# FFN 1's last projection as seven block products in two sweeps

**Trace summary.** How to read it: one execution, slowest core, us unless ns; L and a number is a source line. 1 busy time by engine, 2 the same in 40 slices (tenths; PEclk the granted TensorE clock), 3 DMA queues, 4 the chain that set the end, 5 groups by cost and what they waited for, 6 DMA issues and landing times.

```text
span 1628.6 us, 20633 instructions
## 1 busy us (share of the span) xinstructions
PE 1601.9 (98%) x7892; PEld 1317.6 (81%) x7892; DVE 931.5 (57%) x1311; ACT 626.4 (38%) x826; POOL 188.0 (12%) x121
## 2 busy tenths in 40 slices
PE   6999999999999999999999999999999999999998
PEld 5888788788887888888888877778788888888887
DVE  5579554458897644445323777777355555556233
ACT  5433453242235533334223523353534433334223
POOL 1110033110002011011000001320123110111000
PEclk9999999999999999999999999999999999999999
DMA  9332123118653233332223243222123333333221
GB/s 330 92 113 94 53 77 104 53 52 285 207 182 106 57 95 103 103 88 92 104 103 103 60 125 91 83 78 78 53 78 103 93 101 103 99 83 103 104 103 52
DMA packets 189159, 170.46 MB, mean 105 GB/s; under 512 B 9544, under 2 KB 176805, under 8 KB 189093
## 3 DMA queue, kind: packets, MB, share of 16 engines
q1 hardware_dynamic: 171168, 150.16, 30.0%
q10 hardware_dynamic: 16948, 16.89, 3.2%
q0 software_dynamic: 976, 2.51, 0.5%
HBM read 165.54 MB, written 2.10 MB: 103 GB/s over the span
## 4 chain that ended last, share of the span: by engine, by line
PE 92%; DVE 3%; ACT 2%; DMA 2%; issue 1%; SPq 0%; ACTq 0%; DVEq 0%
PE bank L1378 21%; PE bank L1380 20%; PE bank L1379 20%; PE bank L1393 7%; PE bank L1395 7%; PE bank L1394 7%; PE bank L1480 1%; PE bank L2011 1%; PE bank L1723 1%; PE bank L1386 1%; DMA w_raw<-in_w_in 1%; DVE w_lo L2068 1%; PE bank L1388 1%; PE bank L1387 1%; PE bank L1996 1%; DMA work<-in_ada_w 1%
## 5 line engine op out<-in xcount | busy, mean ns | idle before, releaser
L1378 PE MATMUL bank<-h_hi,w_hi 128*128 128x512 f32 (+1 forms) x1424 | 556.8, 391 | 2.8 <-DVE w_lo L2068 2.0
L1380 PE MATMUL bank<-h_hi,w_lo 128*128 128x512 f32 (+1 forms) x1424 | 548.7, 385 | 0.0
L1379 PE MATMUL bank<-h_lo,w_hi 128*128 128x512 f32 (+1 forms) x1424 | 548.0, 385 | 0.0
L2068 DVE TENSOR_TENSOR w_lo<-w_raw,w_hi 128x2048 fp32r<-128x2048 f32 x112 | 256.6, 2291 | 263.7 <-ACT w_hi L762 263.0
L762 ACT ACTIVATE w_hi<-w_raw 128x2048 fp32r<-128x2048 f32 x129 | 246.3, 1909 | 262.2 <-PE bank L1395 180.3
L1378 PEld LDWEIGHTS bank<-h_hi,w_hi 128*128 128x128 f32 x1424 | 267.6, 188 | 72.2 <-issue 16.1
L1380 PEld LDWEIGHTS bank<-h_hi,w_lo 128*128 128x128 f32 x1424 | 267.8, 188 | 54.2
L1379 PEld LDWEIGHTS bank<-h_lo,w_hi 128*128 128x128 f32 x1424 | 268.0, 188 | 52.1 <-issue 1.0
L1393 PE MATMUL bank<-w_hi,y_hi 128*128 128x512 f32 x352 | 137.8, 391 | 0.0
L1395 PE MATMUL bank<-w_lo,y_hi 128*128 128x512 f32 x352 | 137.0, 389 | 0.0
L1394 PE MATMUL bank<-w_hi,y_lo 128*128 128x512 f32 x352 | 137.0, 389 | 0.0
(11 more groups left out here) (310 smaller groups left out, 1892.4 us busy)
## 6 DMA issues: line engine op xcount, KB each, us to landing
w_raw<-in_w_in SPq DMA_DIRECT2D x94, 512.0 KB, 4.5
w_raw<-in_ffn_w_up SPq DMA_DIRECT2D x44, 512.0 KB, 5.0
w_raw<-in_w_up SPq DMA_DIRECT2D x44, 512.0 KB, 4.6
work<-in_ada_w ACTq DMA_DIRECT2D x16, 1024.0 KB, 7.8
w_raw<-in_ffn_w_down SPq DMA_DIRECT2D x22, 512.0 KB, 4.0
w_raw<-in_w_down SPq DMA_DIRECT2D x22, 512.0 KB, 3.7
work<-in_ada_w SPq DMA_DIRECT2D x8, 1024.0 KB, 12.6
w_raw<-in_w_o SPq DMA_DIRECT2D x8, 512.0 KB, 4.4
```

The lines of the kernel that those rows point to most:

```text
L1378: pe.matmul(dst, w_hi[s][:, at:at + n], hi, start=first, stop=False, skip_group_check=onto)
L1379: pe.matmul(dst, w_hi[s][:, at:at + n], lo, start=False, stop=False, skip_group_check=onto)
L1380: return pe.matmul(dst, w_lo[s][:, at:at + n], hi, start=False, stop=last, skip_group_check=onto)
L2068: dve.tensor_tensor(w_lo[u % 2][:, :], raw[u % 2][:, :], w_hi[u % 2][:, :].bitcast(FP32), ALU.subtract)\
```

**Old kernel.**

| what | value |
|---|---|
| time, median of 3 runs | 1629.94 us (1627.71 to 1634.13) |
| profiled execution, its span | 1628.6 us |
| PE busy | 1601.9 us, 98% |
| DVE busy | 931.5 us, 57% |
| ACT busy | 626.4 us, 38% |
| POOL busy | 188.0 us, 12% |
| one operation of the convolutions ahead (DVE, L2669, 128 x 511) | 742 ns |
| one low part of a unit of weights (DVE, L2068, 128 x 2048) | 2291 ns |
| one product of hidden tiles (POOL, L714, 128 x 512) | 1298 ns |
| a transfer of w_down, 512 KB, from issue to landing | 4.0 us (median) |
| chain that ended last | PE 92%, DVE 3%, ACT 2%, DMA 2% |

**Reference program.**

```python
def conv_ffn(h, w_up, dw_w, w_down):
    u = causal_dwconv(h @ w_up, dw_w)
    a, v = jnp.split(u, 2, axis=-1)
    return (jax.nn.silu(a) * v) @ w_down

# in first_block
        h = rms_norm(x, cm_pre_g[l]) * (1.0 + sc_c) + sh_c
        y = conv_ffn(h, ffn_w_up[l], ffn_dw_w[l], ffn_w_down[l])
        x = x + g_c * rms_norm(y, cm_post_g[l])
```

**Modification.** The projection is cut into 2 x 2 x 2 blocks: token halves (256), hidden halves (even and odd tiles) and column halves (512). The eight products of blocks become seven products of sums of blocks. The first sweep over the 11 pairs of hidden tiles makes four products (24 matmuls per unit), the second sweep three (18 matmuls per unit); there are 22 units in place of 11. VectorE sums the weights (`weight_sums`) and GpSimd the hidden tiles (`hidden_sums`), both on float32 data before it is taken apart. Between the sweeps ScalarE copies four banks and VectorE combines banks (`aside`, `between`). The weights are read twice (a unit of the first sweep leaves out one block), into four slots. The last two units are interleaved, and `rows_turned` for the first half stands behind the projection, no longer inside its last unit.

```diff
+        PAIR = FT // 2
+        BEFORE = {"1": 0, "2": 1}
+        DOWN = U["down1"]
+        def place(u):
+            g = u - DOWN
+            return g % 4 if 0 <= g < FT else u % 2
         def loaded_at(u):
-            return 32 * (u // 2 + 1) + (16 if u >= IFA and (u - IFA) % 2 == 0 else 0)
+            return sum(48 if v == IFA else 32 for v in range(u + 1) if place(v) == place(u))
+        raw_at = [raw[0], raw[1], area(FT * S + 4 * S, UNIT), area(FT * S, UNIT)]
+        def stage(j):
+            return area(FT * S + 10 * S + j % 2 * S, S)
+        def pair_of(j):
+            return area(j * 2 * S, 2 * S)
+        def parts_at(y, h, g):
+            flat = lambda a: a.rearrange("p a b -> p (a b)")
+            if g < 2 or g >= FT - 2:
+                return flat(y[:, 2 * (g % 2):2 * (g % 2) + 2, :])
+            k = 2 * ((g - 2) % 4)
+            return flat(h[:, k:k + 2, :])
+        def down_weights(w, h, g):
+            if g == FT - 2:
+                return h[:, 4:8, :].rearrange("p a b -> p (a b)")
+            return w[(DOWN + g) % 2][:, :]
+        QUAD = S // 2
+        FIRST = ((0, 0, 0), (3, 3, 5), (2, 1, 1), (1, 2, 4))
+        SECOND = ((1, 1, 0), (0, 2, 1), (2, 0, 4))
...
+            def down_rows(w_down):
+                for g in range(FT):
+                    u, dst, r = DOWN + g, raw_at[g % 4], g % PAIR * 2 * P
+                    if g < 2:
+                        before(u)
+                    elif g < 4:
+                        sp.wait_ge(sem("hid"), FT + 1)
+                    else:
+                        sp.wait_ge(parted[u % 2], u // 2 - 1)
+                    put(u, dst[:, 0:D], w_down[r:r + P, :])
+                    if g < PAIR:
+                        put(u, dst[:, D:D + S], w_down[r + P:r + 2 * P, S:2 * S])
+                    else:
+                        put(u, dst[:, D:2 * D], w_down[r + P:r + 2 * P, :])
+            down_rows(A["ffn_w_down"][0])
...
-                        pool.wait_ge(sem("silu" + n), i * 2 + k + 1)
-                        conv_done(k, 1, i)
-                        pool.tensor_tensor(work[:, bass.ds(i * (2 * S) + k * S, S)], cbuf[:, k, 0, :], cbuf[:, k, 1, :],
-                                           ALU.mult).then_inc(sem("hid" + n), 1)
+                        tile(i, k)
+                for j in range(2):
+                    hidden_sums(j)
+                tile(PAIR - 1, 0)
+                tile(PAIR - 1, 1)
+                for g in range(2, FT):
+                    hidden_sums(g)
+            def hidden_sums(g):
+                j, step = g % PAIR, sem("pool_step")
+                pair, e = pair_of(j), stage(j)
+                b11, b12, b21, b22 = (pair[:, q * QUAD:(q + 1) * QUAD] for q in range(4))
+                if g < PAIR:
+                    pool.wait_ge(sem("hid"), 2 * j + 3)
+                    if j >= 2:
+                        pool.wait_ge(sem("down_lo1"), j - 1)
+                    pool.tensor_tensor(e[:, 0:QUAD], b12, b22, ALU.subtract).then_inc(step, 1)
+                    pool.wait_ge(step, g + 1)
+                    pool.tensor_tensor(e[:, QUAD:2 * QUAD], b11, e[:, 0:QUAD], ALU.subtract)
+                    pool.tensor_tensor(b12, b11, b12, ALU.subtract).then_inc(sem("hid_sums"), 1)
+                else:
+                    pool.wait_ge(sem("down_lo1"), j + 1)
+                    pool.tensor_tensor(b12, b12, b22, ALU.add).then_inc(step, 1)
+                    pool.wait_ge(step, g + 1)
+                    pool.tensor_tensor(b12, b21, b12, ALU.subtract).then_inc(sem("hid_sums"), 1)
...
                     for k in range(2):
-                        if not begun:
+                        if last and k and n == "1":
+                            down_hi(0)
+                        elif not begun:
                             split(up + k + 1, i * 2, 2)
                         if last:
-                            part_hi(k)
...
+                def down_hi(g):
+                    act.wait_ge(sem("weight_sums"), g + 1)
+                    act.wait_ge(w_used, DOWN + (g - 2 if g == FT - 2 else g - 1))
+                    dst, src = down_weights(w_hi, h_hi, g), raw_at[g % 4]
+                    if g < PAIR:
+                        ins = act.activation(dst[:, :], src[:, :], ACT.Copy)
+                    else:
+                        ins = act.activation(dst[:, 0:3 * S], src[:, S:4 * S], ACT.Copy)
+                    ins.then_inc(hi_done, 1)
+                def hidden_hi(g):
+                    j = g % PAIR
+                    act.wait_ge(sem("hid_sums"), g + 1)
+                    if g >= 2:
+                        act.wait_ge(w_used, DOWN + (2 if g >= FT - 2 else max(g - 3, 0)))
+                    dst, pair = parts_at(y_hi, h_hi, g), pair_of(j)
+                    if g < PAIR:
+                        act.activation(dst[:, 0:S], pair[:, 0:S], ACT.Copy)
+                        ins = act.activation(dst[:, S:2 * S], stage(j), ACT.Copy)
+                    else:
+                        ins = act.activation(dst[:, 0:3 * QUAD], pair[:, QUAD:4 * QUAD], ACT.Copy)
+                    ins.then_inc(sem("down_hi1"), 1)
+                def aside(m):
+                    if m:
+                        act.wait_ge(w_used, DOWN + PAIR)
+                    else:
+                        act.wait_ge(sem("first_done"), 1)
+                    for c, dst in ((0, sq), (4, tbuf)):
+                        act.activation(dst[:, m, :], bank[T["down1"][c + 2 * m].bank][:, :], ACT.Copy).then_inc(sem("aside"), 1)
                 up_units(0, begun=True)
                 with act.Fori(1, FT // 2 - 1) as i:
                     up_units(i)
                 up_units(FT // 2 - 1, last=True)
+                if n == "1":
+                    down_hi(1)
+                    hidden_hi(2)
+                    hidden_hi(3)
+                    for g in range(1, FT - 1):
+                        if g == PAIR:
+                            aside(1)
+                        down_hi(g + 1)
+                        if g + 3 < FT:
+                            hidden_hi(g + 3)
+                        if g == PAIR - 1:
+                            aside(0)
+                    split(DOWN + FT)
+                    return
...
+                def product(g, m, kinds):
+                    whole = g < PAIR
+                    w_h, w_l = down_weights(w_hi, h_hi, g), down_weights(w_lo, h_lo, g)
+                    p_h, p_l = parts_at(y_hi, h_hi, g), parts_at(y_lo, h_lo, g)
+                    for part, weight, c in kinds:
+                        t = T["down1"][c + 2 * m]
+                        if g == 0:
+                            wait_free(pe, t)
+                        if g == PAIR:
+                            pe.wait_ge(*{0: (sem("aside"), 2 * m + 1), 1: (sem("mid"), 4 * m + 3), 4: (sem("mid"), 4 * m + 4)}[c])
+                        a, b = part * QUAD + m * P, weight * S
+                        hi, lo = p_h[:, a:a + P], p_l[:, a:a + P]
+                        pe.matmul(bank[t.bank][:, :], hi, w_h[:, b:b + S], start=g == 0, stop=False, skip_group_check=True)
+                        pe.matmul(bank[t.bank][:, :], lo, w_h[:, b:b + S], start=False, stop=False, skip_group_check=True)
+                        mm = pe.matmul(bank[t.bank][:, :], hi, w_l[:, b:b + S], start=False, stop=not whole, skip_group_check=True)
+                        if g == FT - 1:
+                            done(mm, t)
+                    return mm
+                def down_ready(g):
+                    weights_ready(DOWN + g)
+                    pe.wait_ge(sem("down_lo1"), g + 1)
+                if n == "1":
+                    for g in range(FT - 2):
+                        down_ready(g)
+                        mm = product(g, 0, FIRST if g < PAIR else SECOND)
+                        if g == PAIR - 1:
+                            mm.then_inc(sem("first_done"), 1)
+                        mm = product(g, 1, FIRST if g < PAIR else SECOND)
+                        mm.then_inc(w_used, 1)
+                    a, b = FT - 2, FT - 1
+                    c11, c21, c12 = SECOND
+                    down_ready(a)
+                    product(a, 0, (c11, c21))
+                    product(a, 1, (c11, c21))
+                    product(a, 0, (c12,))
+                    down_ready(b)
+                    product(b, 0, (c11, c21))
+                    product(b, 1, (c11, c21))
+                    product(b, 0, (c12,))
+                    product(a, 1, (c12,)).then_inc(w_used, 1)
+                    product(b, 1, (c12,))
+                    return
                 down_unit(0, first=True)
                 down_unit(1)
                 with pe.Fori(0, 4) as i:
@@ -1893,11 +2084,8 @@
                         down_unit(d, i)
                 down_unit(10, last=True, behind=behind)
-            def under_last(c):
-                if c == 2 * TT - 2:
-                    rows_turned("down1", "res", 0)
-
-            ffn("1", under_last)
+            ffn("1")
```

(144 more changed lines are left out.)

**Estimate beforehand.** The prediction took VectorE to become the projection's bound in place of TensorE. Its terms, 2.5 us from VectorE's pace, 3.5 from late loads and 4 from the tail, made 10 us slower: 1639.5 us, range 1630 to 1648 us.

**Outcome.** Change in run time: +1.8%.

| | time, median | ratio to before, 95% interval |
|---|---|---|
| before | 1629.68 us (4 runs) | |
| changed | 1660.25 us (1659.16 to 1665.81, 4 runs) | 1.0183 [1.0153, 1.0214] |

The changed kernel is 30.6 us slower, where 10 us were forecast. The whole loss lies in the projection. From its first matmul to the first h_lo behind it went 121.0 us before (777.0 to 897.99) and 149.7 us after (776.84 to 926.56), 28.7 us more, and the profiled spans differ by 28.9 us (1628.6 and 1657.5).

A forecast was written before the change was run, and what follows sets the result against it.

The forecast's parts named there:

- TensorE's saving: In the projection: the change drops 66 of 528 matmuls, 14.8 us less TensorE work, a gain eaten by VectorE's work.
- VectorE becomes the bound: In the projection's sweeps: VectorE's work about doubles to some 109 us, so the projection takes 121 us where 118.5 stood.
- The late loads of units 2 and 3: Early first sweep: these loads wait for the last hidden tile, so VectorE, in order, stands still: 3.5 us more.
- The tail: Behind the projection: row block work and turning of half 0, formerly under its matmuls, add about 4 us of idle TensorE.
- The mechanism for the other side: Both sweeps: VectorE's operations overlap more, it stays ahead of TensorE, half of 14.8 us stays, 1622 us; no separate chance given.

**Why the prediction had the direction right and the size wrong.**

**The main cause.** VectorE, which prepares the operands, sets the pace of the changed projection (it is busy for 19.6 to 19.9 of every 20 us between 800 and 880 us), and GpSimd's sums of hidden tiles hold it up. Both engines read float32 tiles from SBUF with two-input operations, and where they meet one waits until the other's instruction ends: VectorE's 128x512 operation took 1.22 us in place of 0.68, and 128x2048 took 2.82 in place of 2.29. With GpSimd's sums alone left out the kernel took 1640.8 us in place of 1660.3: 19.4 us of the 30.6 us lost. The prices do not add up, though. With VectorE's own sums of weights left out and GpSimd's kept, it took 1633.1 us, 27.1 us less, and with both left out 1630.8 us, 29.5 us less. With either of them left out VectorE needs no more time per unit of the first sweep than TensorE; the two together make it the bound there.

**TensorE's saving, said to be 14.8 us.** It is real, and it never came to the end of the kernel. With all sums of weights and hidden tiles left out, the kernel took 1630.8 us against 1629.1 before. TensorE's waits at the start (6.4 us) and in the tail (3.5 us), the half clock behind them (2.8 us for matmuls, 1.2 us for the transposes that turn the first rows) and 0.6 us in the second sweep add up to 14.5 us.

**VectorE becomes the bound, at 5.4 us per unit (one pair of hidden tiles and its weights) of the first sweep and 4.5 us in the second.** VectorE was the bound, but at 6.77 us per unit of the first sweep, and up to 7.84 us at the change of sweeps (840.15 to 847.99). This is the step that failed: the prediction took the durations of VectorE's operations when they run by themselves, and had no term for GpSimd's sums, so that they cost VectorE nothing, and gave no reason for it. The sizes were right where GpSimd was silent: with its sums left out VectorE's unit took 5.27 us in the first sweep, and in the changed kernel itself 4.40 us in the second once GpSimd had finished (877.71 to 882.11). At 5.27 us VectorE is not the bound: TensorE then started its units of the first sweep 5.44 us apart, nearly all without a wait, and only in the second sweep, at 4.40 against 4.08, did it wait for VectorE.

The loss forecast, 10 us, is near what was measured with GpSimd's sums left out, 1640.8 - 1629.1 = 11.8 us. In part that is luck: the slow clock behind the start's wait (1.7 us in that run, 12 matmuls in 4.38 us in place of 2.72) and in the transposes (1.7 us, 3.65 in place of 1.91) was not in the sum.

**The trace of before had a sign of it.** VectorE's two operations of 128x512 at 241.22 us took 5.28 us together, where such a pair took 1.28 at 101.03, and GpSimd was then making a low part of weights:
```profile
101.03 1.28 DVE L2093 TENSOR_TENSOR y_lo<-work,y_hi 128x512 fp32r<-128x512 f32 x2
...
241.22 5.28 DVE L2093 TENSOR_TENSOR y_lo<-work,y_hi 128x512 fp32r<-128x512 f32 x2 [0.36 <-ACT y_hi L786]
```
```profile
240.74 4.60 POOL L675 TENSOR_TENSOR w_lo<-w_raw,w_hi 128x2048 fp32r<-128x2048 f32 x1 [7.87 <-ACT w_hi L762]
```
The group's mean hides it; the largest duration beside the median (4678 and 682 ns) tells it.

**The late loads of units 2 and 3, 3.5 us.** The prediction had VectorE stand still until the transfer of unit 2's weights lands. Right: it stood 3.78 us. But what such a wait is worth depends on what is behind it. With 2.2 us of other work, the low part of unit 1's weights, put into the gap, VectorE's idle time fell only to 1.99 us, its next operations met GpSimd's, and the time stayed at 1660.1 us.

**The tail, 4 us.** The prediction had TensorE idle that long while the row norms behind the projection are worked out. Right in size: TensorE waited 3.87 us for the scaled rows, and the 16 transposes that turn the rows of tokens 0 to 255 then took 3.65 us where they had taken 1.91. The second part, the clock after an idle stretch, had not been counted.

**What was not the cause.** TensorE's spells at half clock (granted clock 0.74 between 780 and 800 us, 0.83 to 0.91 in three of the four stretches of 20 us behind) look like a reason and cost next to nothing inside the sweeps. VectorE was never idle for more than 0.4 of 20 us between 800 and 880 us, so that slow matmuls did not hold it up, and the units of matmuls there mostly waited for it. What the idle time at the start itself costs is not shown: with the low part of unit 1's weights made earlier, TensorE's wait ahead of unit 1 fell from 7.98 to 2.34 us, but the one ahead of unit 2 grew from 2.59 to 8.38 us, with the slow matmuls behind it, and the time was the same.

**The mechanism for the other side** was that VectorE's operations would overlap more than counted, so that half of TensorE's saving stays. They took longer than counted instead. With the weight sums left out, so that VectorE was not the bound, the meetings with GpSimd were still there (1.23 us for 128x512) and the kernel took 1633.1 us, 7.7 us less than with the meetings gone and the weight sums kept.

**What to carry to other kernels.**

Work handed from VectorE to GpSimd isn't free for VectorE if both read SBUF with two inputs: here moving 55 small sums back to VectorE cost nothing (1658.9 against 1660.3 us), for over the whole projection they took from VectorE as much by waiting as they would by being done there. Before a product with fewer matmuls is built, the engine that prepares its operands has to be costed per unit, with the time that it loses where engines meet, against TensorE's shorter time per unit. And a saving in the middle of a kernel has to outlast the start and the end of its stage: here all of the 14.8 us were lost, nearly all of it there, even with the sums left out.

**What was unexpected of the hardware.**

- Where VectorE's and GpSimd's operations met, VectorE's loss hardly depended on its own size, 0.54 us for 512 columns (0.68 to 1.22) and 0.53 us for 2,048 (2.29 to 2.82), and GpSimd lost more: its 128x256 sum took 2.79 us beside a 128x2048 operation of VectorE, and 0.73 us alone.
- An operation of VectorE with one input in PSUM kept its 0.68 to 0.70 us beside a GpSimd sum.
- After 6.4 and 8 us without matmuls TensorE began at half clock, and some 12 matmuls were 0.43 us apart before the pace of 0.23 us came back. "TensorE: Matmul & The Clock Gate" of the Trainium skill puts an idle TensorE at 1.2 GHz and a busy one at 2.4, in its table of clock states, and the two paces agree with these levels. Behind shorter waits it was not always so: after 2.34 us none of the next 24 matmuls was slow, with the low part of unit 1's weights made earlier, and in the changed kernel, after 2.12 us at 843.02, the pace fell to 0.43 us within 0.6 us.
